# A decoder step on one core: the last stage placed inside the experts' block, ahead of the overflow check

**Profiler page.** One profiled execution on the slowest core, in us unless ns is written; L12 is line 12 of the kernel. 1 busy time (PEld: TensorE's weight loads), 2 busy tenths in 40 slices (PEclk: granted clock), 3 DMA queues, 4 the chain that ended last, 5 costly groups with the idle time before them and its releaser, 6 DMA issues. The chain is left out here.

```text
span 1555.5 us, 20164 instructions
## 1 busy us (share of the span) xinstructions
PE 1457.7 (94%) x8083; PEld 692.7 (45%) x8083; DVE 640.2 (41%) x1041; ACT 217.2 (14%) x395; POOL 0.3 (0%) x5
## 2 busy tenths in 40 slices
PE   6999999968879999999999999999999999999976
PEld 4777777655644433333333333333333333333333
DVE  5555566354356323333333333333333233233243
ACT  3101100131200111111111111111011011011022
POOL 0000000000000000000000000000000000000000
PEclk9999999999989999999999999999999999999988
DMA  5899999729999958999999999999999999999940
GB/s 193 341 371 373 381 376 378 296 96 388 419 414 411 396 198 351 409 429 428 429 428 428 429 429 428 429 429 428 429 428 429 429 429 428 429 429 428 429 202 31
DMA packets 49120, 584.10 MB, mean 376 GB/s; under 512 B 6124, under 2 KB 8656, under 8 KB 12208
## 3 DMA queue, kind: packets, MB, share of 16 engines
q1 hardware_dynamic: 46760, 573.93, 88.8%
q10 hardware_dynamic: 2312, 9.48, 1.5%
HBM read 569.71 MB, written 67.80 MB: 410 GB/s over the span
## 5 line engine op out<-in xcount | busy, mean ns | idle before, releaser
L1905 PE MATMUL eG<-ring,hBT 128*64 128x512 f32 x1008 | 262.6, 599 | 2.4 <-DMA ring<-w 2.4
L1905 PE MATMUL eL<-ring,hBT 128*64 128x512 f32 x1008 | 259.0, 592 | 0.0
L1947 PE MATMUL eY<-ring,hBT 128*64 128x512 f32 x1024 | 233.9, 598 | 22.0 <-ACT hBT L1987 22.0
L2056 DVE SCALAR_TENSOR_TENSOR h<-eS,rgg,h 128x512 f32<-128x512 f32 (+1 forms) x192 | 135.0, 743 | 208.9 <-PE eS L1931 205.1
L2029 DVE TENSOR_SCALAR xT<-eG 128x512 f32<-128x512 f32 x32 | 22.1, 692 | 301.8 <-PE eL L1905 301.8
L1905 PEld LDWEIGHTS eL<-ring,hBT 128*64 128x64 f32 x1008 | 72.4, 137 | 143.9 <-issue 143.9
L433 PE MATMUL psT<-whi,xhi 128*128 128x512 f32 x336 | 136.0, 405 | 0.0
L1947 PEld LDWEIGHTS eY<-ring,hBT 128*64 128x64 f32 x1024 | 67.9, 136 | 144.5 <-issue 114.9
L433 PE MATMUL psT<-wlo,xhi 128*128 128x512 f32 x336 | 131.7, 392 | 0.0
L433 PE MATMUL psT<-whi,xlo 128*128 128x512 f32 x336 | 130.8, 389 | 0.0
L1905 PEld LDWEIGHTS eG<-ring,hBT 128*64 128x64 f32 x1008 | 66.1, 136 | 129.8 <-issue 119.5
(11 more groups left out here) (424 smaller groups left out, 1267.5 us busy)
## 6 DMA issues: line engine op xcount, KB each, us to landing
ring<-w SPq DMA_DIRECT2D x190, 2048.0 KB, 19.0
wraw<-w_in SPq DMA_DIRECT2D x42, 1024.0 KB, 8.3
k_s<-cache_k SPq DMA_DIRECT2D x8, 2040.0 KB, 12.6
v_s<-cache_v SPq DMA_DIRECT2D x8, 2040.0 KB, 13.2
ring<-CT ACTq DMA_DIRECT2D x8, 1024.0 KB, 11.4
C_s<-ring SPq DMA_DIRECT2D x8, 1024.0 KB, 16.1
k_s<-cache_k SPq DMA_DIRECT2D x4, 2032.0 KB, 11.5
v_s<-cache_v SPq DMA_DIRECT2D x4, 2032.0 KB, 12.3
```

Source lines behind the costliest of these rows:

```text
L1905: last = pe.matmul(ps[64 * hh:64 * hh + 64, :], xgT[:, k % 4, (k // 4) * CAP:(k // 4 + 1) * CAP], src[:, c, col:col + 512], start=False, s ...
L1947: last = pe.matmul(pY[64 * hh:64 * hh + 64, :], acT[:, k % 4, (k // 4) * CAP:(k // 4 + 1) * CAP], ring[:, c, col:col + 512], start=False, ...
L2056: dve.scalar_tensor_tensor(out=x, in0=pSc[c][0:R, :], scalar=rgg[0:R, t:t + 1], in1=x, op0=ALU.mult, op1=ALU.add).then_inc(S["acc"], 1)
```

**Starting point.**

| | before |
|---|---|
| time, median of 3 (lowest to highest) | 1562.01 us (1559.85 to 1562.86) |
| the profiled execution's own time | 1557.24 us |
| its span in the profile | 1555.5 us |
| mean granted TensorE clock over the span | 0.985 |
| TensorE busy with matmuls | 1457.7 us (94%) |
| VectorE busy | 640.2 us (41%) |
| ScalarE busy | 217.2 us (14%) |

**Reference program.**

```python
def finish(h, hA, hB, ga, gb, p, w_pa, w_pb, w_o, norm2, w_router, b_router, w1, b1, w2, b2, norm3, w_ple, w_ple_gate):
    ...
    h = h + moe(rmsnorm(h, norm2).reshape(B * T, D), w_router, b_router, w1, b1, w2, b2).reshape(B, T, D)
    h = h + (p.astype(h.dtype) @ w_ple) * jax.nn.sigmoid(rmsnorm(h, norm3) @ w_ple_gate)
    return h

# in reference(): y_prompt = rmsnorm(hp, norm_f), y_sample = rmsnorm(hs, norm_f)
```

**Change tried.** The second block is gone. Its work, now in `tail_pe`, `tail_act`, `tail_dve` and `tail_sp`, follows the first pass of the experts in the same block, in the experts' own PSUM tiles, and the check for more passes comes behind it (on SyncE and ScalarE the count is loaded before the tail). If more passes are needed, they run after the tail, and the tail runs again; with these inputs they are not. The gated sum goes to a tile of its own, `h3`, so that `h` stays as it is for that case. The order of tiles is 0, 2, 1. The transposes of tile 0 (`turn`, `turned`) stand between the fourth and the fifth scatter of the last expert; TensorE then does the first half of tile 0's product, the transposes of tile 2, the second half, the transposes of tile 1, the product of tile 2, and the two halves of tile 1. On VectorE and ScalarE the final normalisation of tiles 0 and 2 comes before the second half of tile 1's product is evicted, and three activations on `idle` load tables of functions ahead of their use. The load of `norm_f` waits for the last expert's weights to be used.

Long runs of removed lines are cut; they are the code of the second block, shown above, and `passes`.

```diff
--- before.py
+++ after.py
@@ -1823,7 +1823,7 @@
     S = {n: sem(ap, "e_" + n) for n in names}
     OUT = 6
-    def experts(p, pe=None, act=None, dve=None, sp=None):
+    def experts(p, pe=None, act=None, dve=None, sp=None, between=None):
@@ -1969,7 +1969,10 @@
             body(0)
             body(1)
             each(pe, body, 2)
-            scatter(E - 1, range(OUT))
+            scatter(E - 1, range(4))
+            if between:
+                between()
+            scatter(E - 1, (4, 5))
         if act is not None:
             def rows(e):
@@ -2077,38 +2080,13 @@
                 low(e)
             each(dve, body)
             gates(E - 1)
...
+            add(E - 1, range(4))
+            if between:
+                between()
+            add(E - 1, (4, 5))
+    fX = ((pG, pL), (pY, pC))
+    fS, fT = pSc[0], (pA, pB)
     rflat = ring[:, :, :].rearrange("p c n -> p (c n)")
     sgp = rflat[:, 0:2 * D].rearrange("p (t n) -> p t n", t=2)
     sgw = rflat[:, 2 * D:2 * D + 256]
@@ -2119,155 +2097,225 @@
     dump = rflat[:, 9 * D:10 * D]
     rq = rflat[:, 10 * D:10 * D + 1]
     st4 = rflat[:, 10 * D + 8:10 * D + 20]
+    idle = rflat[:, 10 * D + 24:10 * D + 26]
+    h3 = rflat[:, 12 * D:15 * D].rearrange("p (t n) -> p t n", t=3)
+    squares = rflat[:, 16 * D:19 * D].rearrange("p (t n) -> p t n", t=3)
     s_nf = sem(ap, "s_normf")
-    s_pa, s_pe_ = sem(ap, "f_products"), sem(ap, "f_products_out")
+    s_fp, s_fo = sem(ap, "f_products"), sem(ap, "f_products_out")
     s_h3, s_y, s_rs, s_hn = (sem(ap, "f_" + n) for n in ("h3", "y", "rstd", "h3_normf"))
-    ORDER = (2, 0, 1)
+    SEEN = (0, 2, 1)
+    stored_before = n_stored[0]
+    def added(eng, r, t):
+        eng.wait_ge(S["acc"], OUT * E * (PASSES if r else 1) - OUT + 2 * t + 2)
+    def turn(pe, r, t):
+        i = SEEN.index(t)
+        added(pe, r, t)
+        if i == 0:
+            pe.wait_ge(S["xgT"], (E + 1) * (PASSES if r else 1))
+        for half in range(2):
+            if i:
+                pe.wait_ge(s_x2e, 6 + 6 * r + 2 * (i - 1) + half + 1)
+            for q in range(4):
+                k = 4 * half + q
+                last = pe.transpose(fT[half][:, q * P:q * P + ROWS[t]], h[0:ROWS[t], t, k * P:(k + 1) * P],
+                                    ident[0:ROWS[t], 0:ROWS[t]])
+            last.then_inc(s_x2t, 1)
+    def turned(dve, r, t):
+        i, R = SEEN.index(t), ROWS[t]
+        for half in range(2):
+            dve.wait_ge(s_x2t, 6 + 6 * r + 2 * i + half + 1)
+            dve.tensor_tensor(uT[:, 4 * half:4 * half + 4, t * P:t * P + R],
+                              fT[half][:, :].rearrange("p (q n) -> p q n", q=4)[:, :, 0:R],
+                              n3c[:, 4 * half:4 * half + 4].unsqueeze(2).to_broadcast([P, 4, R]), ALU.mult).then_inc(s_x2e, 1)
+    def tail_pe(pe, r):
+        def product(t, c):
+            for k in range(KT):
+                if c == 0 and k % 4 == 0:
+                    pe.wait_ge(s_x2e, 6 + 6 * r + 2 * SEEN.index(t) + k // 4 + 1)
+                last = pe.matmul(fX[t][c][:, :], uT[:, k, t * P:(t + 1) * P], wa_[k][:, c * 512:(c + 1) * 512],
+                                 start=(k == 0), stop=(k == KT - 1))
+            last.then_inc(s_fp, 1)
+        pe.wait_ge(s_wa, 96)
+        product(0, 0)
+        turn(pe, r, 2)
+        product(0, 1)
+        turn(pe, r, 1)
+        pe.wait_ge(s_x2e, 6 + 6 * r + 4)
+        for k in range(KT):
+            for g in range(4):
+                last = pe.matmul(fS[32 * g:32 * g + 32, 0:D // 4], uT[:, k, SEQ:TOK], wa_[k][:, g * 256:(g + 1) * 256],
+                                 start=(k == 0), stop=(k == KT - 1))
+        last.then_inc(s_fp, 1)
+        product(1, 0)
+        product(1, 1)
+    def tail_act(act, r):
+        def square(out, x, total):
+            act.activation(out, x, ACT.Square, accum_out=total).then_inc(s_sq, 1)
+        for t in SEEN:
+            R = ROWS[t]
+            added(act, r, t)
+            square(squares[0:R, t, :], h[0:R, t, :], st3[0:R, t:t + 1])
+        for i, t in enumerate(SEEN):
+            R = ROWS[t]
+            act.wait_ge(s_mq, 4 + 6 * r + i)
+            act.activation(st3[0:R, t:t + 1], st3[0:R, t:t + 1], ACT.Sqrt).then_inc(s_rt, 1)
+        act.activation(idle[:, 0:1], ones[:, 0:1], ACT.Sigmoid)
+        def gate(n, t, c):
+            act.wait_ge(s_fp, 5 * r + n)
+            act.activation(sgp[:, t, c * 512:(c + 1) * 512], fX[t][c][:, :], ACT.Sigmoid, scale=st3[:, 3 + t:4 + t]).then_inc(s_fo, 1)
+        act.wait_ge(s_rs, 4 * r + 3)
+        gate(1, 0, 0)
+        gate(2, 0, 1)
+        act.wait_ge(s_h3, 4 * r + 1)
+        square(y[:, 0, :], h3[:, 0, :], st4[:, 0:1])
+        act.wait_ge(s_fp, 5 * r + 3)
+        act.activation(sgw, fS[:, 0:D // 4], ACT.Sigmoid, scale=rq).then_inc(s_fo, 1)
+        act.wait_ge(s_h3, 4 * r + 2)
+        square(y[0:NS, 2, :], h3[0:NS, 2, :], st4[0:NS, 2:3])
+        gate(4, 1, 0)
+        for i, t in enumerate((0, 2)):
+            R = ROWS[t]
+            act.wait_ge(s_mq, 7 + 6 * r + i)
+            act.activation(st4[0:R, 4 + t:5 + t], st4[0:R, 4 + t:5 + t], ACT.Sqrt).then_inc(s_rt, 1)
+        act.wait_ge(s_h3, 4 * r + 3)
+        square(dump[:, 0:512], h3[:, 1, 0:512], st4[:, 1:2])
+        act.activation(idle[:, 0:1], ones[:, 0:1], ACT.Sigmoid)
+        gate(5, 1, 1)
+        act.activation(idle[:, 1:2], ones[:, 0:1], ACT.Sqrt)
+        act.wait_ge(s_h3, 4 * r + 4)
+        square(dump[:, 512:D], h3[:, 1, 512:D], st4[:, 3:4])
+        act.wait_ge(s_mq, 9 + 6 * r)
+        act.activation(st4[:, 5:6], st4[:, 5:6], ACT.Sqrt).then_inc(s_rt, 1)
+        act.wait_ge(s_rs, 4 * r + 4)
+        act.wait_ge(s_hn, 2 * r + 1)
+        act.activation(y[:, 1, 0:512], hn[:, 0:512], ACT.Copy, scale=st4[:, 9:10]).then_inc(s_y, 1)
+    def tail_dve(dve, r):
+        link = Chain(dve)
+        for i, t in enumerate(SEEN):
+            R = ROWS[t]
+            dve.wait_ge(s_sq, 4 + 7 * r + i)
+            dve.tensor_scalar(st3[0:R, t:t + 1], st3[0:R, t:t + 1], 1.0 / D, EPS, ALU.mult, ALU.add).then_inc(s_mq, 1)
+        dve.wait_ge(s_rt, 4 + 6 * r)
+        dve.reciprocal(st3[:, 3:4], st3[:, 0:1]).then_inc(s_rs, 1)
+        dve.wait_ge(s_rt, 5 + 6 * r)
+        link(dve.reciprocal(st3[0:NS, 5:6], st3[0:NS, 2:3]))
+        link.many(*[dve.tensor_copy(rq[32 * g:32 * g + 32, :], st3[0:NS, 5:6]) for g in range(3)])
+        dve.tensor_copy(rq[96:128, :], st3[0:NS, 5:6]).then_inc(s_rs, 1)
+        dve.wait_ge(s_rt, 6 + 6 * r)
+        dve.reciprocal(st3[:, 4:5], st3[:, 1:2]).then_inc(s_rs, 1)
+        turned(dve, r, 2)
+        turned(dve, r, 1)
+        dve.wait_ge(s_fo, 5 * r + 2)
+        link(dve.tensor_tensor(sgp[:, 0, :], ple[0], sgp[:, 0, :], ALU.mult))
+        dve.tensor_tensor(h3[:, 0, :], h[:, 0, :], sgp[:, 0, :], ALU.add).then_inc(s_h3, 1)
+        dve.wait_ge(s_fo, 5 * r + 3)
+        link(dve.tensor_tensor(sgw, plew[:, :], sgw, ALU.mult))
+        link.many(*[dve.tensor_copy(tmp2[:, k * 256:(k + 1) * 256], sgw[32 * k:32 * k + 32, :]) for k in range(4)])
+        dve.tensor_tensor(h3[0:NS, 2, :], h[0:NS, 2, :], tmp2, ALU.add).then_inc(s_h3, 1)
+        for i, t in enumerate((0, 2)):
+            R = ROWS[t]
+            dve.wait_ge(s_sq, 7 + 7 * r + i)
+            dve.tensor_scalar(st4[0:R, 4 + t:5 + t], st4[0:R, t:t + 1], 1.0 / D, EPS, ALU.mult, ALU.add).then_inc(s_mq, 1)
+        dve.wait_ge(s_nf, 16 * r + 16)
+        def half(c):
+            a = slice(c * 512, (c + 1) * 512)
+            dve.wait_ge(s_fo, 5 * r + 4 + c)
+            link(dve.tensor_tensor(sgp[:, 1, a], ple[1][:, a], sgp[:, 1, a], ALU.mult))
+            dve.tensor_tensor(h3[:, 1, a], h[:, 1, a], sgp[:, 1, a], ALU.add).then_inc(s_h3, 1)
+            dve.wait_ge(s_h3, 4 * r + 3 + c)
+            dve.tensor_tensor(hn[:, a], h3[:, 1, a], nfb[:, a], ALU.mult).then_inc(s_hn, 1)
+        half(0)
+        for i, t in enumerate((0, 2)):
+            R = ROWS[t]
+            dve.wait_ge(s_rt, 7 + 6 * r + i)
+            link(dve.reciprocal(st4[0:R, 8 + t:9 + t], st4[0:R, 4 + t:5 + t]))
+            dve.scalar_tensor_tensor(out=y[0:R, t, :], in0=h3[0:R, t, :], scalar=st4[0:R, 8 + t:9 + t], in1=nfb[0:R],
+                                     op0=ALU.mult, op1=ALU.mult).then_inc(s_y, 1)
+        dve.wait_ge(s_sq, 9 + 7 * r)
+        link(dve.tensor_scalar(st4[:, 5:6], st4[:, 1:2], 1.0 / D, EPS, ALU.mult, ALU.add))
+        half(1)
+        dve.wait_ge(s_sq, 10 + 7 * r)
+        dve.scalar_tensor_tensor(out=st4[:, 5:6], in0=st4[:, 3:4], scalar=1.0 / D, in1=st4[:, 5:6],
+                                 op0=ALU.mult, op1=ALU.add).then_inc(s_mq, 1)
+        dve.wait_ge(s_rt, 9 + 6 * r)
+        dve.reciprocal(st4[:, 9:10], st4[:, 5:6]).then_inc(s_rs, 1)
+        dve.wait_ge(s_rs, 4 * r + 4)
+        dve.wait_ge(s_hn, 2 * r + 2)
+        dve.tensor_scalar(y[:, 1, 512:D], hn[:, 512:D], st4[:, 9:10], None, ALU.mult).then_inc(s_y, 1)
+    def tail_sp(sp, r):
+        sp.wait_ge(S["used"], 6 * E * (PASSES if r else 1))
```

(74 more changed lines are left out.)

**Forecast.** One chain at the kernel's end, from last scatter-add to store, was taken to set the time; 6.3 us from TensorE's earlier start plus 3.8 behind the last product made 10.1 off 1562.0: 1552 us, between 1548.5 and 1556.

**Outcome.** Run time went down by 0.69%.

The changed kernel takes 1551.03 us (median of 4 runs, 1549.24 to 1551.89) against 1562.43 us (4 runs, 1559.85 to 1563.72): a ratio of 0.9931, 95% interval 0.9919 to 0.9943, so 11.4 us less.

The account below looks back on a forecast made before the run.

Parts of the forecast that it names:

- TensorE starts earlier: Between last scatters and gate products: first product starts near 1502, products ready at 1537.4 instead of 1543.74, 6.3 us gained.
- 33.7 us of work: TensorE's remaining tail work at full clock: 27.48 us large products, 4.23 small tile, about 2 transposes.
- 1.7 us are lost at the low clock: First gate product meets the low granted clock for some 3.5 us and loses about 1.7 us.
- The end: Behind the last product: table load and other tiles' roots and scalings go ahead, leaving 4.3 of 8.1 us; 3.8 gained.
- The check under the store: Overflow check moved behind the tail: its 3.0 us of handover fit under the 3.6 us store, at least mostly.
- The way to be slower: Turns between products keep the clock at 0.50 for all four large products: adds 27.5 us, ends at 1579; slower 0.04.

**Why the prediction was right.**

The main cause: the time fell by 11.4 us because the comparison and the jump of the overflow check, with the meeting of the engines at a block's boundary, no longer stand between the last scatter and the gate products, and because only the second tile's own work is left behind the last product. In the profiles the last product ends 8.02 us earlier, counted from the last subtraction on VectorE, and the stretch from there to the last write is 3.77 us shorter. Undoing each half shows it by the clock of the device too: with the check, the boundary and the late transposes put back together the kernel took 1558.93 us, 7.9 more than the changed one, and with the old order of the end put back alone 1553.77, 2.7 more. The forecast was 1552 us, from a gain of 10.1.

- **TensorE starts earlier (forecast 6.3 us, measured 8.02).** The forecast said that the first tile's transposes go under the last scatters, that the first product starts near 1502 on the scale of before, that 33.7 us of work then follow, and that 1.7 us are lost at the low clock. The start came at 1502.32 on that scale, and 33.39 us later the last product ended. The term that was mis-sized is the clock: the granted clock in the first 3.33 us of products was 0.91 already and 1.00 after it, so about 0.3 us were lost. The forecast laid the low level on the product. It did come, but from about 1505.8 to 1509.2, while the product started at 1508.67, so most of it lay under the transposes and the last scatters. The 33.7 came near in part by luck: the chain shows 28.12 us of large products for the 27.48 forecast, 3.59 instead of 4.23 for the small one and 1.50 instead of about 2 for the transposes. The 4.23 had been read where the clock was partly low (0.68 in its first 2 us), so the forecast counted some of the clock's loss twice.
- **What made the start late.** With the check alone put back ahead of the tail, the last product ended 6.17 us later: 3.51 because it started later and 2.66 because the clock stood at 0.50 for most of the first product. With a block boundary alone it was 2.05 us, with the transposes of tile 0 alone put behind the scatters 1.77. With all three undone it was 10.33 us, near their sum of 9.99. That they simply add up is not shown: the start came later (8.35 us instead of 6.91 in sum) and the products lost less (1.98 instead of 3.08), and TensorE stood still a second time, for 2.52 us, which it did before (2.31) but with none of the three alone. That kernel also had the load of `norm_f` back in its old place, just ahead of this standstill; what part it has is open.
- **What the order of tiles costs.** 10.33 us are more than the 8.02 gained. With the old start, the kernel with the order 0, 2, 1 ended 2.31 us later than the kernel before with 2, 0, 1; its first product, a large one, met the low clock and took 9.31 us instead of 7.32. That the order is the reason is argued, since the order was not changed alone. The forecast had no term for this, and it needed none: in the changed kernel the clock is up early.
- **What in the check costs.** With only the load of the count ahead of the products, and comparison and jump behind, nothing was lost (39.95 against 39.96). So the 3.19 us for which TensorE stood still belong to comparison and jump. The Trainium skill says in "Runtime: NRT & Kernel Launch", section "Instruction fetch mechanics", that a taken branch whose target lies outside the window of code held on the engine forces a DMA fetch and a stall. The trace agrees with it as far as it goes: with the check ahead, two packets of instructions (0.02 MB) were moved within the 3.3 us around that wait, and none in the same place of the changed kernel; which engine fetched them it doesn't tell. In the changed kernel two such packets come behind the last write of `y` instead, where the check now stands; with the check ahead none comes there.
- **The end (forecast 3.8 us, measured 3.77).** With the order of before put back at the end alone, 8.16 us instead of 4.38 passed behind the last product. The rows of before gave this one exactly, since each operation there waits for the one before it.
- **The check under the store (forecast: hidden, at least mostly).** From the last write to the end 3.56 us pass instead of 3.62. That hides a small cost: before, two stores of 512 KB run in this stretch, after only one. In the two kernels with the check put back ahead of the tail, which have one store there as well, the stretch is 3.04 and 3.13 us, so the check under the store costs up to 0.5 us.
- **The way to be slower (clock at 0.50 through all large products, 27.5 us).** It didn't come: from 1512.00 on the clock was at 1.00 to the end of the last product, the transposes between the products included. Even with the check put back ahead, it was at 1.00 again before the first product had ended.

What stays open: the device times put the check at 2.4 us, the trace at 6.17. Single executions of one kernel lie 0.7 to 7.3 us apart, and each kernel has one trace only, so the times can't settle it. The clock's part is the least certain: in kernels with the same code up to the last scatters the clock fell between 1.0 and 3.8 us after the last subtraction, and the first product, started at the same place, took 7.03, 7.32 and 7.35 us.

**What to carry to other kernels.**

A rarely taken branch that every engine has to jump over belongs behind the work that ends the kernel, under the last store, where it cost up to 0.5 us here; the load of its condition may stay ahead. When TensorE has to cross a gap, keep independent work (here one tile's transposes) for it, because the gap can be paid again in clock by the products behind it. And look behind the last product: whatever the last tile doesn't need there, table loads included, can go ahead of it.

**What the runs showed of the hardware.**

- The clock fell ahead of the gap, and it was not back until well behind it. In all eight profiles the granted clock fell to 0.50 between 1.0 and 3.8 us after VectorE's last subtraction, in or shortly behind TensorE's wait of 2.70 us for it. In the changed kernel, where TensorE went on with no gap from the fourth scatter, it was 1.00 again 0.6 us into the first product. With the check ahead, TensorE stood still for 3.19 us; the clock was 0.50 in the first 2.97 us of dense matmuls behind it and 0.65 in the next 4.00, and the product took 2.66 us longer.
- The clock can rise while TensorE stands still. With the boundary alone, a gap of 1.66 us, it was 0.50 up to the gap, rose inside it with no matmul running, and was 1.00 from the first product on.
- On ScalarE a table load of 1.28 us stands directly between two activations: in the changed kernel 1.30 us pass from the end of one (1542.79) to the start of the next (1544.10), and nothing more.
